# A depthwise convolution split over three engines: one tap moved, the partial sums put in SBUF, the join put off by a tile

### What is the reference?

```python
def conv_module(x, w_in, b_in, w_dw, b_dw, ln_g, ln_b, w_out, b_out):
    h = x @ w_in + b_in
    a, g = jnp.split(h, 2, axis=-1)
    h = a * jax.nn.sigmoid(g)
    h = lax.conv_general_dilated(                      # 31 taps, one filter per channel
        h, w_dw[:, None, :].astype(h.dtype), window_strides=(1,),
        padding=[(CONV_WIDTH - 1, 0)], dimension_numbers=("NWC", "WIO", "NWC"),
        feature_group_count=D_MODEL) + b_dw
    h = jax.nn.silu(layernorm(h, ln_g, ln_b))
    return h @ w_out + b_out
```

### What does the change do?

It moves the twelfth tap from the ScalarE and GpSimd pair to VectorE. VectorE's accumulators move from the two PSUM banks to Y2, a new part of BIG in SBUF, with a pair of them for even and a pair for odd tiles. At the end of a tile VectorE adds its two accumulators to one another, and the sum is added into Y only after six taps of the next tile (for the last tile, right away). The wait ahead of a tile's taps is for the join of two tiles before.

```diff
-POOL_TAPS = 12
+POOL_TAPS = 11
@@
         TP = big(18944, 4, T)
+        Y2 = big(20992, 4, T)
@@
             def join(j):
 
                 dve.wait_ge(s_yp, (j + 1) * (POOL_TAPS - 1))
-                link(v.tensor_tensor(Y[:, j, :], Y[:, j, :], PS[:, 6, :], ALU.add))
-                v.tensor_tensor(Y[:, j, :], Y[:, j, :], PS[:, 7, :], ALU.add).then_inc(s_y, 1)
+                v.tensor_tensor(Y[:, j, :], Y[:, j, :], Y2[:, 2 * (j % 2), :], ALU.add).then_inc(s_y, 1)
 
             for j in range(KT):
                 glu(j)
                 dve.wait_ge(s_h, j + 1)
-                if j >= 1:
-                    dve.wait_ge(s_y, j)
+                if j >= 2:
+                    dve.wait_ge(s_y, j - 1)
 
                 for w in range(POOL_TAPS, TAPS):
-                    to = PS[:, 6 + (w - POOL_TAPS) % 2, :]
+                    to = Y2[:, 2 * (j % 2) + (w - POOL_TAPS) % 2, :]
                     tap, weight = HP[:, j, w:w + T], dwT[:, j, w:w + 1]
                     if w >= POOL_TAPS + 2:
                         dve.wait_ge(s_dve, chain[0] - 1)
@@
                     else:
                         v.scalar_tensor_tensor(to, tap, weight, to, ALU.mult, ALU.add).then_inc(s_dve, 1)
+                    if w == POOL_TAPS + 5 and j >= 1:
+                        join(j - 1)
                 dve.wait_ge(s_dve, chain[0])
-                join(j)
+                link(v.tensor_tensor(Y2[:, 2 * (j % 2), :], Y2[:, 2 * (j % 2), :], Y2[:, 2 * (j % 2) + 1, :], ALU.add))
+            join(KT - 1)
             dve.wait_ge(s_y, KT)
```

### What does the profiler show before the change?

One profiled execution on the slowest core, in us unless ns is written; L12 is line 12 of the kernel. 1 busy time (PEld: TensorE's weight loads), 2 busy tenths in 40 slices (PEclk: granted clock), 3 DMA queues, 4 the chain that ended last, 5 costly groups with the idle time before them and its releaser, 6 DMA issues.

```text
span 2564.8 us, 35605 instructions
## 1 busy us (share of the span) xinstructions
PE 2316.4 (90%) x9437; PEld 1623.7 (63%) x9437; DVE 1611.3 (63%) x1745; ACT 1069.0 (42%) x1207; POOL 744.0 (29%) x690
## 2 busy tenths in 40 slices
PE   8848979999999999959999999797999999999994
PEld 4313556666666666649988888455666666666663
DVE  5773566666666666542377887536666666666665
ACT  3442135545555555422243333112455455555552
POOL 4760124434334433300000000003344343433332
PEclk9968889999999999979999999889999999999997
DMA  6210359999999999743322223033999999999994
GB/s 209 66 33 0 123 201 344 349 332 348 344 347 351 322 360 346 242 126 93 90 75 74 80 85 117 9 115 128 345 352 356 329 350 346 350 349 338 349 334 134
DMA packets 189297, 592.57 MB, mean 231 GB/s; under 512 B 18781, under 2 KB 88453, under 8 KB 153908
## 3 DMA queue, kind: packets, MB, share of 16 engines
q1 hardware_dynamic: 165140, 517.92, 56.1%
q0 software_dynamic: 24096, 73.88, 12.3%
HBM read 547.11 MB, written 51.38 MB: 233 GB/s over the span
## 4 chain that ended last, share of the span: by engine, by line
DMA 32%; PE 32%; POOLq 12%; issue 10%; DVE 4%; POOL 3%; ACT 1%; SPq 0%; DVEq 0%; ACTq 0%
DMA acc<-BIG,IDXS 29%; PE PS L1452 10%; POOLq L545 10%; PE PS L1436 5%; PE PS L1234 4%; PE PS L1268 2%; DMA BIG<-xrows,IDXG 2%; PE PS L1343 2%; PE PS L1364 1%; POOL IDXG L571 1%; PE PS L1465 1%; PE PS L1490 1%; POOL IDXS L585 1%; PE PS L1287 1%; PE PS L1477 1%
## 5 line engine op out<-in xcount | busy, mean ns | idle before, releaser
L994 DVE TENSOR_TENSOR WL<-W,WH 128x2048 fp32r<-128x2048 f32 x276 | 620.3, 2289 | 190.5 <-ACT WH L690 190.5
L690 ACT ACTIVATE WH<-W 128x2048 fp32r<-128x2048 f32 x276 | 512.4, 1907 | 6.7 <-DMA W<-in_exp_w_gate 4.2
L1364 PE MATMUL PS<-W,BIG 128*128 128x512 f32 x1104 | 502.8, 599 | 2.0 <-DVE BIG L1006 2.0
L1343 PE MATMUL PS<-WH,XH 128*128 128x512 f32 x1104 | 444.7, 403 | 0.7 <-DVE XL L987 0.7
L1343 PE MATMUL PS<-WH,XL 128*128 128x512 f32 x1104 | 433.0, 392 | 0.0
L1343 PE MATMUL PS<-WL,XH 128*128 128x512 f32 x1104 | 431.0, 390 | 0.0
L594 POOL DMA_INDIRECT acc<-BIG,IDXS x138 | 326.2, 2364 | 334.0 <-issue 309.1
L1364 PEld LDWEIGHTS PS<-W,BIG 128*128 128x128 f32 x1104 | 201.7, 193 | 204.4 <-issue 201.8
L987 DVE TENSOR_TENSOR XL<-PS,XH 128x1024 fp32r<-128x1024 f32 x138 | 169.0, 1225 | 129.6 <-ACT XH L684 129.6
L1343 PEld LDWEIGHTS PS<-WH,XL 128*128 128x128 f32 x1104 | 208.0, 188 | 45.5
L1343 PEld LDWEIGHTS PS<-WL,XH 128*128 128x128 f32 x1104 | 208.9, 189 | 39.5
(11 more groups left out here) (233 smaller groups left out, 2988.9 us busy)
## 6 DMA issues: line engine op xcount, KB each, us to landing
W<-in_exp_w_gate SPq DMA_DIRECT2D x138, 1024.0 KB, 6.8
W<-in_exp_w_up SPq DMA_DIRECT2D x138, 1024.0 KB, 8.7
W<-in_exp_w_down SPq DMA_DIRECT2D x138, 1024.0 KB, 7.9
RAW<-in_w_kv SPq DMA_DIRECT2D x48, 512.0 KB, 3.7
RAW<-in_attn_w_q SPq DMA_DIRECT2D x24, 512.0 KB, 3.7
W<-in_conv_w_in SPq DMA_DIRECT2D x8, 1024.0 KB, 11.4
acc<-BIG SPq DMA_DIRECT2D x9, 512.0 KB, 3.7
W<-in_conv_w_out SPq DMA_DIRECT2D x4, 1024.0 KB, 6.5
```

The source lines that it names most:

```text
L690: A(WH[:, s, c, :], W[:, 3 * s + c, :], ACT.Copy).then_inc(s_wh[l], 1)
L994: v.tensor_tensor(WL[s][:, c, :], W[:, 3 * s + c, :], WH[:, s, c, :].bitcast(F32), ALU.subtract).then_inc(s_wl[l], 1)
L1343: last = mm(PS[:, 3 + s, :].rearrange("p (a b) -> p a b", a=2), a, w, start=(k == 0 and i == 0), stop=(k == KT - 1 and i == 2))
L1364: last = mm(PS[:, 5 + h, :], HTm[:, s, k * P:(k + 1) * P], wd[:, k, h * 512:(h + 1) * 512], start=(k == 0), stop=(k == 1))
```

### How fast was the old version?

| | us |
|---|---|
| median of 3 executions (lowest, highest) | 2564.67 (2561.67, 2566.5) |
| profiled execution, its own time | 2566.5 |
| its span in the profile | 2564.8 |
| stage of the taps: start of the first gated product (35.31) to end of the last join (183.61) | 148.3 |
| one tile in it: VectorE's 17 chained taps; its 2 unchained taps; POOL's 11 additions | 11.28; 1.41; 14.77 |
| busy in that stage: DVE, POOL, ACT, PE | 117.2, 111.7, 72.2, 107.7 |

### What did the forecast say?

The prediction took POOL's additions to bound the convolution stage before, and DVE and POOL taking turns after: 8 x 26 = 208 us, 60 us more than 148.3, nothing given back. It forecast 2625 us, range 2590 to 2660.

### What happened to the run time?

Change in run time: +2.4%.

| | before | after |
|---|---|---|
| median us (lowest, highest; 4 runs each) | 2565.59 (2561.67, 2574.55) | 2625.68 (2621.37, 2629.42) |
| span of the profiled execution | 2564.8 | 2638.1 |
| stage of the taps | 148.3 | 201.0 (36.16 to 237.17) |
| one tile, gated product to gated product | 18.5 | 25.13 |

The ratio of after to before is 1.0238, 95% interval 1.0208 to 1.0268: 60 us slower, against 2625 us forecast.

A forecast was written before the change was run, and what follows sets the result against it.

The forecast's parts named there:

- What bounded the stage before: Convolution stage: every channel tile waits for POOL's additions, 1.27 us each, 111.7 us for 88; DVE idles 3.8 us per tile.
- The forecast for that case: Convolution stage, changed kernel: DVE alone would need 15.5 us per tile, of which 18 chained taps at 0.66 us.
- The turns: Convolution stage: DVE's chained taps and joins, reading two SBUF tensors, take turns with POOL's additions; 28.2 us a tile, nothing hidden.
- one incident in the routing: Trace rows where a POOL addition took 2.97 us (shortest 2.34) and DVE's next SBUF operation 2.59 instead of 0.62.
- Which access matters: Convolution stage: chained taps and both joins read two SBUF tensors; before, taps with one input in PSUM show no such wait.
- the stage's sum: Convolution stage: eight tiles at 26 us make 208 us, 60 us more than 148.3.
- its lower bound of 25.2: Convolution stage, one tile: 25.2 us when taking turns with 20 changes of 0.15 us hidden.
- the two unchained taps: Convolution stage, DVE's sum per tile: two taps put at 0.75 us each within 15.5 us.
- the hiding of 0.15 per change: Between DVE and POOL: about 0.15 us hides at a change of turns, as 3.58 us together against 3.91 summed.
- nothing would be given back: After the convolution stage: nothing later gives back the stage's 60 us; the rest of the kernel waits for its end.
- The way to the other side: Convolution stage: the engines run side by side, a tile takes 15.5 us, the kernel 2541 us, 24 less; chance of faster 0.10.

### Why was the prediction right?

The main cause is this: moving the accumulators of the chained taps from PSUM to SBUF gave each of them two SBUF inputs, and VectorE (DVE) instructions of that kind take turns with the additions of GpSimd (POOL), which read two SBUF tensors too. Beside POOL a tap took 1.74 us instead of 0.75, an addition 1.60 instead of 1.27, and a tile 25.13 us instead of 18.5. With the accumulators back in PSUM and all else of the change kept, a tile took 15.50 us and the kernel 2548.88 us, 1.1% faster than before (interval 0.8% to 1.5%). With the accumulators moved to SBUF and nothing else changed, a tile took 25.41 us and the kernel 1.9% more than before (interval 1.4% to 2.4%).

- **What bounded the stage before.** The prediction said that each tile waited for POOL's additions, which left DVE idle 3.8 us per tile. That held: with one addition fewer and the join put off, but without the turns, DVE alone bounds the tile. The forecast for that case was 15.5 us a tile, and the run with PSUM accumulators measured 15.50.
- **The turns.** They were read from one incident in the routing, where a POOL addition and two DVE operations held each other up: a DVE product of two SBUF tensors held back the addition, and the addition the next DVE operation. The rule carried over to the taps. In the changed kernel one DVE operation and one addition alternate strictly, one pair per 1.675 us, for as long as POOL adds. By themselves they would take 0.75 + 1.27 = 2.02 us one after the other, so 0.35 us hides per pair, 0.17 per change of turns; the prediction took 0.15 from the incident. When POOL is done, the taps fall back to 0.67 us apart, so an accumulator in SBUF is not slow in itself. Half of the evidence was of another kind than the prediction took it for: the DVE operation of the incident that took 2.59 us instead of 0.62 is a multiplication by a scalar, which reads one SBUF tensor and writes to SBUF. The same trace has a case that fits the taps, a DVE comparison of two SBUF tensors that started beside a POOL addition and took 2.84 us, where the others of its kind take 0.69 (start, duration):

```profile
308.98 2.34 POOL L623 TENSOR_TENSOR BIG<-BIG 128x1024 f32<-128x1024 f32 x1 [1.59 <-ACT BIG L674]
309.03 2.84 DVE L930 TENSOR_TENSOR BIG<-BIG,s 128x512 f32<-128x512 f32 x1
```

- **Which access matters.** The prediction put it on two SBUF inputs. With the taps of the changed kernel reading their accumulator from PSUM and still writing to SBUF (this leaves out the accumulation, so only the stage can be compared), they took 0.74 us beside POOL and a tile 15.51, so a tap's output has no part in it. By the Trainium skill (SBUF — State Buffer, section SBUF: two separate sides) VectorE and GpSimd share a pair of SBUF ports; a DVE instruction with two SBUF inputs contends for it only with a GpSimd instruction that reads SBUF, and whoever comes second blocks fully. The taps and POOL's additions agree with that; in the recorded spans the block is not quite full, by 0.17 us at each change. It does not hold for every POOL instruction that reads SBUF: in the trace of the kernel before, POOL's multiplication by a scalar ran beside DVE operations on two SBUF tensors that took 0.42 us, as long as one of that size with POOL idle. Here the measurement decides: what the runs show is shown for POOL's operations on two SBUF tensors.
- **The size of the stage.** The step that was off is the stage's sum, a little: the tile was put at 26 us and took 25.13, so the stage grew by 201.0 - 148.3 = 52.7 us, not 60. The prediction gave no reason for taking 26 and not its lower bound of 25.2, which was the better figure. One term in it was mis-sized: the two unchained taps were put at 0.75 us each, but with their output in SBUF they took 0.48 each (0.88 for two, one begun before the other's end; 1.41 before). Each addition in turn costs DVE 1.675 - 0.66 = 1.01 us, where the hiding of 0.15 per change gives 0.97. The sum is then 15.5 - 0.5 + 10 x 1.01 = 25.1 (15.5 for DVE alone, 0.5 less for the two unchained taps).
- **What followed the stage.** The prediction said that nothing would be given back, and nothing was: the output projection started 53.7 us later (208.28 to 261.96) and the first scatter of the first expert stage 53.8 us later (383.5 to 437.3). The difference of the medians is 60.1, its interval 53.4 to 68.8. That the median forecast was hit so closely (2625 against 2625.68) is thus in part luck: the stage grew by some 7 us less than forecast, and 6 us or so that nobody forecast lie behind it. The profiled execution, itself 14 us above the median, shows its further excess in the two expert stages, which last 5.6 us longer in the first layer and 14.0 in the second, from first scatter to last, and whose code did not change. Whether the change has a part in that, or it is their spread between executions (8 us among the four timed ones, 18 among all seven), stays open.
- **The way to the other side.** It was that both engines run side by side and the kernel takes 2541 us. That is what the kernel does once the taps have an input in PSUM (2548.88 us on a chip where the kernel before took 2577.76).

### What carries over to other kernels?

When work is split between VectorE and GpSimd, count for every VectorE instruction that runs beside GpSimd additions how many tensors it reads from SBUF: keep a running sum in PSUM and the two run side by side; put it in SBUF and each GpSimd addition of 128x512 costs VectorE about 1 us more. Look at multiplications by a scalar from SBUF to SBUF too: they read one tensor, and one was still held up for 2 us. A change with several parts should be priced part by part: here the moved tap and the put-off join were worth 23.6 us of the stage, and the move of the sums that came with them took 76. If only the last tap of a chain writes to SBUF, the put-off join needs no further PSUM bank.

### What did the runs show of the hardware that was not expected?

- The turns are strict: although DVE's next tap was ready each time, POOL got in after every single one, so the cost goes by the number of POOL's additions: 1.01 us for each of ten in the changed kernel (a tile of 25.13 us), and about the same for each of eleven with the accumulators alone moved (25.41, with one tap fewer).
- A DVE multiplication of 128x512 by a scalar took 0.48 us from SBUF to SBUF and 0.75 us from SBUF to PSUM, in the same place of the same chain.
- Two rows of the trace of the kernel before bound the rule from two sides (start, duration). POOL's multiplication by a scalar, from SBUF to SBUF, did not slow a DVE operation on two SBUF tensors: 0.42 us, and 0.42 for one of that size with POOL idle. And a DVE reduction that reads one SBUF tensor and writes to SBUF ran beside a POOL product of two SBUF tensors with neither longer: 2.29 us, and 0.73 where the median of its line is 0.727. The DVE multiplication by a scalar that waited 2 us for a POOL addition also reads one SBUF tensor and writes to SBUF; what sets it apart from the reduction, no run here tested.

```profile
304.60 2.79 POOL L621 TENSOR_SCALAR BIG<-X 128x1024 f32<-128x1024 f32 x1
305.65 0.42 DVE L924 TENSOR_TENSOR BIG<-BIG,base 128x256 f32<-128x256 f32 x1
...
314.44 2.29 DVE L936 TENSOR_REDUCE g<-BIG 128x32 f32<-128x2048 f32 x1
315.84 0.73 POOL L536 TENSOR_TENSOR BIG<-BIG 128x256 f32<-128x256 f32 x1 [4.51 <-ACT BIG L663]
```
